# Reordering the steps of a stick-breaking attention pipeline on five engines

## What was changed

The order of instructions changes on four engines, and three lists of steps change with it; no instruction is added, removed or given another shape.

- TensorE: within a step the filler stands ahead of the correction instead of behind it. The fillers of `rq` stand at steps 7, 8, 9, 11, 13, 16, 17, 18 (before: 7, 9, 10, 12, 14, 16, 17, 18).
- ScalarE: the exponential of the weights of unit step - 2 stands between Abs and Exp of the step's own unit (before: behind Ln). Splits stand ahead of `pair_out_act` instead of behind it. Tiles of `rq` are emptied at steps 8, 11, 16, 18 (before: 9, 12, 16, 18).
- VectorE: the step's splits stand ahead of the wait for GpSimd's mask instead of at the step's end.
- GpSimd: the mask of the weights stands ahead of the mask of the softplus.
- Splits: split 7 moves from step 8 to step 7, which then has splits 6 and 7. Splits 6 and 7 feed the second half of the first `rq` tile.

```diff
@@ -516,12 +516,12 @@
             for step in range(len(UNITS) + 2):
+                if step >= 2:
+                    pool.wait_ge(wexp_done, step - 1)
+                    keep_before(wts[:, (step - 2) % RING, :, 0:P]).then_inc(wts_done, 1)
                 if step < len(UNITS):
                     pool.wait_ge(soft_raw, step + 1)
                     keep_before(soft[:, step % RING, :, 0:P]).then_inc(soft_done, 1)
-                if step >= 2:
-                    pool.wait_ge(wexp_done, step - 1)
-                    keep_before(wts[:, (step - 2) % RING, :, 0:P]).then_inc(wts_done, 1)
@@ -746,11 +746,6 @@
                     chain(nc.scalar.activation(z, ps[:, b:b + 2, 0:n], ACT.Abs))
-                if step < len(UNITS):
-                    chain.wait()
-                    chain(nc.scalar.activation(z, z, ACT.Exp, scale=-1.0))
-                    chain.wait()
-                    nc.scalar.activation(z, z, ACT.Ln, bias=1.0).then_inc(ln_done, 1)
                 if 2 <= step < len(UNITS) + 2:
@@ -759,14 +754,19 @@
                     nc.scalar.activation(wts[:, u % RING, :, 0:n_u], ps[:, b:b + 2, 0:n_u], ACT.Exp).then_inc(wexp_done, 1)
+                if step < len(UNITS):
+                    chain.wait()
+                    chain(nc.scalar.activation(z, z, ACT.Exp, scale=-1.0))
+                    chain.wait()
+                    nc.scalar.activation(z, z, ACT.Ln, bias=1.0).then_inc(ln_done, 1)
                 if step in V_DONE:
                     fill_out("sbv", v_sb, 3 - V_DONE.index(step), V_DONE.index(step))
                 if step in R_DONE:
                     fill_out("rq", q_r, R_DONE.index(step), R_DONE.index(step))
+                for g in range(*SPLIT_AT.get(step, (0, 0))):
+                    split(2 * slabs["sbv"].chunk0 + g)
                 if step >= 6 and step % 4 == 2:
                     pair_out_act(act, step // 4 - 1)
-                for g in range(*SPLIT_AT.get(step, (0, 0))):
-                    split(2 * slabs["sbv"].chunk0 + g)
@@ -1576,14 +1576,14 @@
                 if step < len(UNITS):
                     z_pair(step)
-                if 2 <= step < len(UNITS) + 2:
-                    less_soft(step - 2)
                 if step in V_PIECES:
                     nth, half = divmod(V_PIECES.index(step) + 1, 2)
                     fill("sbv", nth, 3 - nth, half)
                 if step in R_PIECES:
                     nth, half = divmod(R_PIECES.index(step), 2)
                     fill("rq", nth, nth, half)
+                if 2 <= step < len(UNITS) + 2:
+                    less_soft(step - 2)
                 if step >= 3:
                     pair_out(step - 3)
@@ -1843,9 +1843,9 @@
-R_PIECES = (7, 9, 10, 12, 14, 16, 17, 18)
-R_DONE = (9, 12, 16, 18)
-SPLIT_AT = {1: (5, 6), 7: (6, 7), 8: (7, 8), 10: (8, 9), 12: (9, 10), 18: (10, 13)}
+R_PIECES = (7, 8, 9, 11, 13, 16, 17, 18)
+R_DONE = (8, 11, 16, 18)
+SPLIT_AT = {1: (5, 6), 7: (6, 8), 10: (8, 9), 12: (9, 10), 18: (10, 13)}
```

## The program it belongs to

```python
def stick_breaking_attention(q, k, v):
    S, d = q.shape[1], q.shape[3]
    scale = d ** -0.5
    outs = []
    for i in range(S // Q_BLOCK):
        start, end = i * Q_BLOCK, (i + 1) * Q_BLOCK
        z = jnp.einsum('bqhd,bkhd->bhqk', q[:, start:end], k[:, :end]).astype(jnp.float32) * scale
        t_pos = jnp.arange(start, end)[:, None]
        s_pos = jnp.arange(end)[None, :]
        mask = s_pos < t_pos
        log_1m = jnp.where(mask, jax.nn.log_sigmoid(-z), 0.0)
        between = lax.cumsum(log_1m, axis=3, reverse=True) - log_1m
        w = jnp.where(mask, jnp.exp(jax.nn.log_sigmoid(z) + between), 0.0)
        outs.append(jnp.einsum('bhqk,bkhd->bqhd', w.astype(v.dtype), v[:, :end]))
    return jnp.concatenate(outs, axis=1)
```

## Baseline

| | |
|---|---|
| median of three runs | 1842.91 us (1840.38 to 1843.68) |
| the profiled execution | 1842.91 us, span 1841.2 us |
| PE busy | 1687.3 us, 92% of the span |
| DVE busy | 445.8 us, 24% |
| ACT busy | 388.7 us, 21% |
| POOL busy | 109.0 us, 6% |
| mean granted clock of TensorE | 0.963 |

### One profiled run, no edit

The page is one execution under the profiler, slowest core; times in us unless marked ns, Lnnn a source line. Parts: engine busy times, 40 slices in busy tenths (PEclk is TensorE's granted clock), DMA queues, the critical chain, the costliest instruction groups (busy, mean ns, idle before and its releaser), DMA issues.

```text
span 1841.2 us, 35938 instructions
## 1 busy us (share of the span) xinstructions
PE 1687.3 (92%) x15480; PEld 941.2 (51%) x15480; DVE 445.8 (24%) x806; ACT 388.7 (21%) x603; POOL 109.0 (6%) x185
## 2 busy tenths in 40 slices
PE   7999999999999996899898989899998989899980
PEld 5767687888788764243343433334343333343330
DVE  4354526325544345410000100000000000010005
ACT  5454233333334324000010000001000000000002
POOL 0010000000000020000000000000000000000005
PEclk9999999999999998899999999999999999999995
DMA  6202221224234334699999999999999999999976
GB/s 234 69 23 94 83 95 38 85 98 155 75 112 161 115 92 183 248 408 397 408 398 409 406 400 408 397 406 400 405 408 391 409 407 394 400 393 407 407 289 245
DMA packets 105421, 504.25 MB, mean 274 GB/s; under 512 B 10528, under 2 KB 21424, under 8 KB 56016
## 3 DMA queue, kind: packets, MB, share of 16 engines
q1 hardware_dynamic: 83904, 461.40, 63.8%
q0 software_dynamic: 7856, 27.17, 4.7%
q10 hardware_dynamic: 13504, 13.25, 2.1%
HBM read 486.45 MB, written 15.34 MB: 273 GB/s over the span
## 4 chain that ended last, share of the span: by engine, by line
PE 79%; DMA 10%; DVE 4%; issue 3%; ACT 2%; SPq 1%; POOL 1%; ACTq 0%; DVEq 0%; POOLq 0%
PE ps L1770 28%; PE ps L1795 13%; PE ps L1457 9%; PE ps L1458 9%; PE ps L1459 9%; DMA ring<-in_w_exp_in 4%; DMA ring<-in_w_exp_out 3%; PE ps L1760 1%; PE ps L1735 1%; PE ps L1554 1%; DVE work L1439 1%; PE ps L1609 1%; PE ps L1745 1%; PE ps L1628 1%; DMA h_rows<-work 1%
## 5 line engine op out<-in xcount | busy, mean ns | idle before, releaser
L1770 PE MATMUL ps<-ring,moe 128*32 128x512 f32 x5440 | 608.8, 605 | 6.8 <-DMA ring<-in_w_exp_in 6.5
L1770 PEld LDWEIGHTS ps<-ring,moe 128*32 128x32 f32 x5440 | 169.1, 112 | 431.2 <-issue 400.5
L1795 PE MATMUL ps<-ring,moe 128*32 128x256 f32 x5440 | 299.8, 379 | 1.5 <-DMA ring<-in_w_exp_out 1.5
L1389 DVE TENSOR_SCALAR moe<-ps 128x768 f32<-128x768 f32 (+1 forms) x32 | 27.7, 866 | 906.9 <-PE ps L1770 906.9
L1795 PEld LDWEIGHTS ps<-ring,moe 128*32 128x32 f32 x5440 | 163.0, 110 | 126.6 <-DMA ring<-in_w_exp_out 3.4
L997 DVE TENSOR_TENSOR wl<-raw,wh 128x1024 fp32r<-128x1024 f32 x104 | 126.2, 1224 | 261.3 <-ACT wh L665 261.1
L665 ACT ACTIVATE wh<-raw 128x1024 fp32r<-128x1024 f32 x104 | 109.1, 1059 | 257.5 <-PE ps L1459 256.7
L1457 PE MATMUL ps<-oph,wh 128*128 128x512 f32 x384 | 151.1, 394 | 2.4 <-DVE work L1130 1.6
L905 ACT ACTIVATE moe<-ps 128x768 f32<-128x768 f32 (+1 forms) x32 | 23.6, 739 | 610.1 <-DVE moe L1389 610.1
L1458 PE MATMUL ps<-opl,wh 128*128 128x512 f32 x384 | 150.0, 391 | 0.0
L1459 PE MATMUL ps<-oph,wl 128*128 128x512 f32 x384 | 149.9, 390 | 0.0
(11 more groups left out here) (262 smaller groups left out, 1311.9 us busy)
## 6 DMA issues: line engine op xcount, KB each, us to landing
ring<-in_w_exp_in SPq DMA_DIRECT2D x256, 1024.0 KB
ring<-in_w_exp_out SPq DMA_DIRECT2D x128, 1024.0 KB, 22.3
raw<-in_w_in SPq DMA_DIRECT2D x26, 1024.0 KB, 5.1
raw<-in_w_ckv SPq DMA_DIRECT2D x8, 1024.0 KB, 5.2
y_main<-moe ACTq DMA_DIRECT2D x84, 96.0 KB, 9.4
raw<-in_w_ret_o SPq DMA_DIRECT2D x4, 1024.0 KB, 5.1
raw<-in_w_mix_out SPq DMA_DIRECT2D x4, 1024.0 KB, 5.3
raw<-in_w_cq SPq DMA_DIRECT2D x4, 1024.0 KB, 5.4
```

What stands on the lines that cost most here:

```text
L1389: nc.vector.tensor_scalar(act_n[:, 0:g], ps[:, 0:g, 256:512].rearrange("p j (n a) -> p j a n", a=2), 1.0 - LIMIT, 1.0 + LIMIT, ALU.max, AL ...
L1770: ins = nc.tensor.matmul(ps[32 * s:32 * s + 32, j, :], xt[:, k, 32 * j:32 * j + 32], w[:, s, :, :], start=False, stop=(k == KT - 1), tile_ ...
L1795: ins = nc.tensor.matmul(y_bank(s, j), at[:, a, j, q, :], w[:, a, s, :], start=False, stop=(q == W2 - 1 and a == 1), tile_position=(0, 32 ...
```

## Measured

Change in run time: +0.82%.

| | before | after |
|---|---|---|
| median | 1842.91 us | 1856.9 us (1854.98 to 1862.71) |
| ratio, 95% interval | 1 | 1.0082 [1.0066, 1.0097] |
| span of the profiled execution | 1841.2 us | 1856.0 us |
| first attention matmul to first matmul of the next projection | 99.43 us | 115.04 us |
| TensorE idle in it | 5.74 us | 16.76 us |

The change made the kernel slower by 14.0 us by these medians, and by some 15 us by the ratio. The ratio is of fast runs alone; one further run of the changed kernel took 1954.57 us at a mean granted clock of 0.876 and is not among them.

The account below looks back on a forecast made before the run. TensorE was taken to bound the reordered stage. New and remaining waits of 16.3 us against at most 8.8 us won made it 7.5 us slower: 1850 us, range 1842 to 1856.

Parts of the forecast that it names:

- the list of new waits: Three new waits foreseen on TensorE in the reordered stage: filler at step 8, scores in ten steps, fillers needing bank 7.
- A hole at step 8: TensorE's filler waits for halves split only at step 7: some 4.2 us, plus 3 us of clock.
- Ten short waits of the scores: Only a weights-times-values group covers the exponential between correction and next scores: 0.3 us in ten steps, 3 us.
- Five waits of a filler for the emptied bank 7: A filler waits for Exp, Ln and the copy, with no correction ahead: 0.9 us five times, 4.4 us.
- Old waits that stay: Waits of the kernel before, in steps without filler, were to remain: some 1.7 us.
- the 16.3 forecast: Sum in us of the foreseen new waits, their clock loss and the old waits that stay, in the reordered stage.
- the 8.8 of before: Most that could be won in the stage: 5.7 us of TensorE idle time plus about 3.1 us of clock.
- The old wait of 2.5 us of the scores for the exponential: Score matmul waits for ScalarE's exponential behind a later unit's Exp and Ln; 2.5 us removed, probably with its clock dip.

## Looking back

### Why the direction was right and the size wrong

The prediction was that the reordering makes the kernel 7 us slower, 1850 us with a range up to 1856; it took 1856.9 us, 14.0 us more than before. **The step that failed** is the list of new waits: it counted those of the filler and of the scores, and put at nothing, without a reason, those of the products of weights and values and the dips of the clock behind them. These came to 11.4 us; how, is said below.

**The main cause** is that two new orders meet. TensorE's correction now stands behind some 2.8 us of filler, and ScalarE's exponential, which needs that correction, now stands ahead of Exp and Ln. ScalarE works through its instructions in program order, so it stands still before the exponential (3.91 us in the step of the largest hole) while Exp could run, and all that follows on it comes late: Ln, the emptying of bank 7, the splits and the copies of finished pairs (ScalarE copies the high part out of PSUM, VectorE makes the low part). The Trainium skill, page "Perfetto Trace Analysis", section "Tensor Engine Instruction (MATMUL, LD_WEIGHTS)", calls ScalarE, VectorE and GpSimd strict FIFO engines; this trace agrees, with Exp starting right behind the exponential and not in the 3.91 us before it. With the rest of the change kept, the stage took 95.45 us with both orders as before, 98.74 us with ScalarE's alone new, 103.71 us with TensorE's alone new and 115.04 us with both new: 3.3 and 8.3 us alone, 19.6 us together. Of that, TensorE's idle time, in which the clock's dips do not count, was 5.2, 5.4, 11.0 and 16.8 us: 0.2 and 5.8 us alone, 11.6 us together. In the same order the wait for the split was 0, 0, 1.7 and 3.9 us, the fillers' for bank 7 0, 0, 0.8 and 2.8 us, and the wait for the last value tile 0.8, 0.8, 1.1 and 2.7 us; these three need both orders to grow to full size. The waits for a pair's low part go with ScalarE's order alone: 1.4, 4.2, 1.4 and 3.9 us. In the times: 1840.45, 1844.0, 1848.09 and 1856.9 us. That the two orders strengthen each other shows in the stage and in the times, though in the times the surplus (16.5 against 3.6 + 7.6 us) is little more than the intervals allow. TensorE's order is the larger half: with it alone put back the whole loss was gone. GpSimd's new order and the new place of the splits were never put back; together with the new lists they cost nothing beside the two old orders (1840.45 us), and what they add beside the new ones is not known.

**A hole at step 8, 4.2 us and a dip of 3 us,** as the filler there needs halves of weights split only at step 7: right. TensorE waited 3.93 us for the split and then ran 5.4 us at a granted clock of 0.50, a loss of 2.7 us. What did not hold is that it can be counted by itself: with the lists of steps put back it shrank to 2.2 us, but the waits for a pair's low part grew from 3.9 to 6.7 us and the kernel took 1860.26 us. The lists were not the cause of the loss.

**Ten short waits of the scores, 3 us,** as the correction now stands right ahead of them: right; nine, 3.0 us.

**Five waits of a filler for the emptied bank 7, 4.4 us:** too high; four, 2.8 us. **Old waits that stay, 1.7 us:** too high; 0.3 us. That these two were 3.0 us too high is luck: it made up for a part of what was left out.

**What was left out**, and made the size wrong, is every consumer of the late engines other than the filler, the correction and the scores. The products of weights and values wait as well. The last unit of the first pair needs the last value tile, which ScalarE empties in the same step, now behind the blocked exponential, Exp and Ln:

```profile
105.38 0.38 ACT L756 ACTIVATE work<-ps 128x256 f32<-128x256 f32 x1 [2.48 <-PE ps L1554]
105.66 0.83 ACT L759 ACTIVATE work<-work 128x768 f32<-128x768 f32 x1
...
106.53 0.84 ACT L761 ACTIVATE work<-work 128x768 f32<-128x768 f32 x1
107.28 0.58 ACT L736 ACTIVATE work<-ps 128x512 f32<-128x512 f32 x1
...
108.00 1.98 PE L1569 MATMUL ps<-work 128*64 128x512 f32 x4 [2.66 <-ACT work L736]
```

Here the bank had been full since about 105 us, and the emptying began at 107.28 us; TensorE waited 2.66 us (0.78 us before the change) and then ran 6.2 us at half clock (3.1 us lost). And the first product of the next pair needs the low part of the last pair's output, which stands on VectorE behind the casts of a unit whose Ln came late:

```profile
164.71 0.68 DVE L416 TENSOR_TENSOR op<-ps,op 128x512 fp32r<-128x512 f32 x1
...
165.54 0.69 PE L1569 MATMUL ps<-work 128*64 128x128 f32 x4 [2.74 <-DVE op L416]
```

That is 2.74 us with a dip that cost 1.7 us, and 1.2 us one pair earlier. These left-out terms are 2.7 + 3.1 + 2.7 + 1.7 + 1.2 = 11.4 us; with the measured 3.9 + 2.7 + 3.0 + 2.8 + 0.3 = 12.7 us of the foreseen ones they make 24.1 us, against the 16.3 forecast and the 8.8 of before: 15.3 us, where the stage grew by 15.6. Two runs bear the left-out terms out: with the bank emptied right behind Abs the waits for it fell from 5.5 to 0.4 us and the time to 1852.09 us; with the low part moved ahead of the mask's wait on VectorE its waits fell from 3.9 to 0.4 us and the time to 1851.32 us.

**The old wait of 2.5 us of the scores for the exponential would go, with its dip:** it did go, but the stage did not keep the gain. With TensorE's order put back and ScalarE's new one kept, that wait was gone and the low part of a pair was waited for instead, up to 3.0 us and with a dip of 6.2 us at 0.50: 1844.0 us, the time of before.

### What to carry to other kernels

When an instruction moves ahead on an engine that works in program order, look at when its input is ready: moved ahead of work that is ready, it holds up that work by the time its own input is late, and a second move that delays that input can make the harm more than the sum of the two (here 11.6 us of idle time against 0.2 + 5.8). To price it, list everything the delayed engine hands out in the step (here also the emptied bank and the finished pair), not only the chain that was meant to become shorter. A hole does not price the lists of steps that made it: with the lists put back, the largest hole shrank by 1.7 us and the waits for a pair's low part grew by 2.8 us.

### What the runs showed of the hardware that was not expected

The clock's share does not follow from the sum of idle time. With both orders put back TensorE was idle 5.2 us in the stage, no wait was longer than 1.4 us, and the granted clock stayed at 1.00; in the kernel before it was idle 5.7 us, one wait being 2.5 us long, and 6.3 us then ran at 0.51, the 1.2 GHz level, which cost 3.1 us. In the changed kernel dips stood behind the holes of 2.66, 3.93 and 2.74 us, and none behind its waits of 1.2 us or less; their lengths, 6.2, 5.4 and 3.4 us, do not go with those of the holes.

Nor is a dip the same in every execution. Up to step 6 the changed kernel and the run with the lists put back are the same program, and both wait 0.96 us there for the emptied bank. In the first the clock stayed up; in the second 3.4 us behind that wait ran at 0.50, which cost 1.7 us. So a difference of 2 us between the stages of two single traces can be one such dip.
